# Two-block additions, the queries' factor in the keys' bound, and a query product on GpSimd, in a two-layer encoder trunk

### What is the reference?

```
def step(state, inp):                    # one chunk of 64 tokens, one direction
    q_c, k_c, v_c, g_c = inp
    b = jnp.cumsum(g_c, axis=-2)
    o_inter = jnp.einsum('bhck,bhkv->bhcv', q_c * jnp.exp(b), state)
    diff = b[:, :, :, None, :] - b[:, :, None, :, :]
    decay = jnp.exp(jnp.where(mask, diff, 0.0)) * mask_f
    scores = jnp.einsum('bhtsk,bhsk->bhts', q_c[:, :, :, None, :] * decay, k_c)
    o = o_inter + jnp.einsum('bhts,bhsv->bhtv', scores, v_c)
...
def hgrn_forget(z, lb):
    f = lb + (1.0 - lb) * jax.nn.sigmoid(z)
    log_f = jnp.log(jnp.maximum(f, F_MIN))
    k = (1.0 - lb) * jax.nn.sigmoid(-z)
    return log_f, k
...
o_gla = bidir_gla(to_heads(gq, GLA_HEADS) * (GLA_DK ** -0.5), k_gla, k_gla, ...)
o_hg = bidir_gla(to_heads(jax.nn.silu(hq), HG_HEADS) * (HG_DK ** -0.5), ...)
```

### What was edited?

The reduction of four blocks becomes one addition of two pairs in place (blocks 0 and 1 get blocks 2 and 3 added), and PE multiplies both remaining blocks with V. The queries' product of the 8-token blocks moves from VectorE to GpSimd, behind the keys' product of the same blocks; its guard factor moves into the exponential as a bias. The factor 128**-0.5 moves from Q into a second table of bounds for the keys, `LBK`. The second copy of the GLA keys is made by ScalarE.

```diff
@@ scores
-                            pe.wait_ge(diag_ready, unit + 1)
-                            pe.wait_ge(own_keys_ready, unit + 1)
+                            pe.wait_ge(own_ready, 2 * unit + 2)
@@ weighted
-                        left = [BLOCKS[:, n % 4, :]] if part == 0 else [masked_scores(n)[:, c * P:(c + 1) * P] for c in range(3)]
-                        sources = [[t], [t, t, 1 - t]][part]
+                        sources = [[t, t], [t, t, 1 - t]][part]
@@ bounded (ScalarE)
-                        fn(K[:, d, 2 + u, :], K[:, d, 2 + u, :], ACT.Copy, scale=LB[:, 2 + L, c:c + 1])
+                        fn(K[:, d, 2 + u, :], K[:, d, 2 + u, :], ACT.Copy, scale=LBK[:, L, c:c + 1])
@@ own (ScalarE)
-                    fn(decays(u, 0), decays(u, 0), ACT.Exp).then_inc(exp_ready, 1)
+                    fn(decays(u, 0), decays(u, 0), ACT.Exp, bias=LOG_SCALE[:, 0:1]).then_inc(exp_ready, 1)
@@ mixer (ScalarE), behind unit("gq", 0)
+                data(act, ("gk", 0, L))
+                fn(K[:, 1, 0:2, :], K[:, 0, 0:2, :], ACT.Copy)
@@ GpSimd
-                    if u >= 2:
-                        pool.wait_ge(query_ready, 2 * L + u // 2)
                     for i, m in enumerate(LEVELS):
                         if i == 1:
+                            x0, x1 = decays(u, 0), decays(u, 1)
                             pool.wait_ge(exp_ready, 10 * n + 3)
-                            x1 = decays(u, 1)
-                            nc.gpsimd.tensor_tensor(x1, x1, K[:, :, u, :], ALU.mult).then_inc(own_keys_ready, 1)
+                            nc.gpsimd.tensor_tensor(x1, x1, K[:, :, u, :], ALU.mult).then_inc(own_ready, 1)
+                            pool.wait_ge(exp_ready, 10 * n + 4)
+                            nc.gpsimd.tensor_tensor(x0, x0, part_of(Q, u * T, [[0, 2], [1, T]]), ALU.mult)\
+                                .then_inc(own_ready, 1)
@@ bounds (VectorE)
-                ts(LB[:, 2:4, :], LB[:, 0:2, :], -1.0, 1.0, ALU.mult, ALU.add).then_inc(lb_ready, 1)
+                link(ts(LB[:, 2:4, :], LB[:, 0:2, :], -1.0, 1.0, ALU.mult, ALU.add))
+                ts(LBK[:, :, :], LB[:, 2:4, :], float(P) ** -0.5, None, ALU.mult).then_inc(lb_ready, 1)
@@ VectorE: diagonal(u), six calls a mixer, and query(piece), two calls a mixer, are removed
-                    stt(x0, x0, SUB_SCALE, part_of(Q, u * T, [[0, 2], [1, T]]), ALU.mult, ALU.mult).then_inc(diag_ready, 1)
-                    ts(Q[:, us, :], Q[:, us, :], float(P) ** -0.5, None, ALU.mult).then_inc(query_ready, 1)
@@ add_up (VectorE)
-                    nc.vector.tensor_reduce(BLOCKS[:, n % 4, :], a[:, 0:512].rearrange("p (c n) -> p n c", c=4),
-                                            mybir.AxisListType.X, ALU.add).then_inc(summed, 1)
+                    tt(a[:, 0:256], a[:, 0:256], a[:, 256:512], ALU.add).then_inc(summed, 1)
@@ mixer (VectorE)
-                tt(K[:, 0, 0:2, :], two, roots, ALU.mult)
-                tt(K[:, 1, 0:2, :], two, roots, ALU.mult).then_inc(emptied["v"], 1)
+                tt(K[:, 0, 0:2, :], two, roots, ALU.mult).then_inc(emptied["v"], 1)
```

More of the change, by code:

```diff
@@ L228, in trunk_kernel @@
         LBX = sb("LBX", [P, 6, 8])
+        LBK = sb("LBK", [P, 2, 8])
         TOT = sb("TOT", [P, 2, 6, 4])
@@ L241, in trunk_kernel @@
         RB = sb("RB", [P, T])
-        BLOCKS = sb("BLOCKS", [P, 4, P])
         WARM = sb("WARM", [P, 3])
@@ L298, in trunk_kernel @@
         bounded_ready = sem("forget_bounded_below")
-        query_ready = sem("query_ready")
         forget_ready = sem("forget_ready")
@@ L306, in trunk_kernel @@
         exp_ready = sem("exp_ready")
-        diag_ready = sem("diag_ready")
-        own_keys_ready = sem("own_block_keys_ready")
+        own_ready = sem("own_block_operands_ready")
         decayed_ready = sem("decayed_ready")
@@ L710, in weighted @@
                             pe.wait_ge(summed, L * SUMS[-1] + SUMS[g])
-                        left = [BLOCKS[:, n % 4, :]] if part == 0 else [masked_scores(n)[:, c * P:(c + 1) * P] for c in range(3)]
-                        sources = [[t], [t, t, 1 - t]][part]
+                        sources = [[t, t], [t, t, 1 - t]][part]
                         o = head_output(head, t)
                         for c, s in enumerate(sources):
-                            last = mm(o, left[c], V[:, s, head * P:(head + 1) * P],
+                            last = mm(o, masked_scores(n)[:, c * P:(c + 1) * P], V[:, s, head * P:(head + 1) * P],
                                       start=(g in FIRST_IN_BANK and c == 0), stop=(part == 1 and c == 2),
@@ L1716, in difference @@
                            ALU.subtract).then_inc(diff_ready, 1)
-                def diagonal(u):
-                    n = L * 6 + u
-                    dve.wait_ge(exp_ready, 10 * n + 4)
-                    if u >= 2:
-                        dve.wait_ge(query_ready, 2 * L + u // 2)
-                    x0 = decays(u, 0)
-                    stt(x0, x0, SUB_SCALE, part_of(Q, u * T, [[0, 2], [1, T]]), ALU.mult, ALU.mult).then_inc(diag_ready, 1)
                 def of_bank(part, piece):
@@ L1754, in at_least @@
                     ts(G[:, :, us, :], G[:, :, us, :], F_MIN, None, ALU.max).then_inc(forget_ready, 1)
-                def query(piece):
-                    us = slice(2 + 2 * piece, 4 + 2 * piece)
-                    dve.wait_ge(col_ready, 6 * L + 3 * piece + 3)
-                    ts(Q[:, us, :], Q[:, us, :], float(P) ** -0.5, None, ALU.mult).then_inc(query_ready, 1)
                 def sums(pair):
@@ L1831, in mixer @@
                 difference(0, 2)
-                diagonal(0)
                 low(base + 7)
@@ L1851, in mixer @@
                 masks(5)
-                diagonal(1)
                 scaled("hq", 0)
@@ L1858, in mixer @@
                 difference(2, 0)
-                query(0)
                 masks(10)
@@ L1868, in mixer @@
                 masks(13)
-                diagonal(2)
                 scaled("hff", 1)
@@ L1882, in mixer @@
                 at_least(1)
-                diagonal(3)
                 low(base + 12)
@@ L1887, in mixer @@
                 difference(4, 0)
-                query(1)
                 low(base + 13)
@@ L1897, in mixer @@
                 masks(22, 23)
-                diagonal(4)
                 difference(5, 0)
@@ L1907, in mixer @@
                 masks(26)
-                diagonal(5)
                 low(base + 16)
```

### What does the profiler show before the change?

One profiled execution on the slowest core, in us unless ns is written; L12 is line 12 of the kernel. 1 busy time (PEld: TensorE's weight loads), 2 busy tenths in 40 slices (PEclk: granted clock), 3 DMA queues, 4 the chain that ended last, 5 costly groups with the idle time before them and its releaser, 6 DMA issues.

```text
span 1651.8 us, 24696 instructions
## 1 busy us (share of the span) xinstructions
PE 1605.2 (97%) x9204; PEld 1406.4 (85%) x9207; DVE 1352.9 (82%) x1248; ACT 1153.7 (70%) x1296; POOL 177.9 (11%) x172
## 2 busy tenths in 40 slices
PE   7999999999999999999999999999999999999997
PEld 7999999999998987788888888888888888888876
DVE  6999555556789967989989988988989989989975
ACT  6887543435787857777777777777777777777765
POOL 0768000000067600000000000000000000000000
PEclk9999999999999999999999999999999999999998
DMA  8324665552433447999999999999999999999970
GB/s 269 103 78 129 203 204 179 191 190 76 134 101 101 172 138 280 359 355 380 355 346 380 353 348 382 353 344 384 353 346 377 356 350 374 361 346 374 362 255 26
DMA packets 181063, 444.62 MB, mean 269 GB/s; under 512 B 10109, under 2 KB 82569, under 8 KB 181001
## 3 DMA queue, kind: packets, MB, share of 16 engines
q1 hardware_dynamic: 180704, 443.67, 75.5%
q10 hardware_dynamic: 296, 0.10, 0.0%
HBM read 442.70 MB, written 1.05 MB: 269 GB/s over the span
## 4 chain that ended last, share of the span: by engine, by line
PE 85%; DVE 7%; ACT 3%; issue 2%; POOL 2%; DMA 0%; DVEq 0%; SPq 0%; ACTq 0%; POOLq 0%
PE bank L568 26%; PE bank L570 26%; PE bank L569 26%; DVE W L1609 2%; PE bank L698 2%; PE bank L894 1%; POOL ring L1557 1%; DVE ring L1706 1%; PE bank L879 1%; ACT W L1072 1%; PE bank L715 1%; DVE hn L1788 1%; DMA ring<-in_w_in_dram 0%; PE bank L887 0%; DVE SR L1776 0%
## 5 line engine op out<-in xcount | busy, mean ns | idle before, releaser
L1609 DVE TENSOR_TENSOR W<-ring,W 128x2048 fp32r<-128x2048 f32 (+1 forms) x421 | 964.1, 2293 | 181.0 <-ACT W L1072 179.0
L1072 ACT ACTIVATE W<-ring 128x2048 fp32r<-128x2048 f32 (+1 forms) x421 | 804.3, 1912 | 338.3 <-PE bank L570 335.2
L568 PE MATMUL bank<-W,VH 128*128 128x512 f32 x896 | 352.4, 393 | 3.2 <-DVE VL L2100 2.0
L570 PE MATMUL bank<-W,VL 128*128 128x512 f32 x896 | 349.8, 390 | 0.0
L569 PE MATMUL bank<-W,VH 128*128 128x512 f32 x896 | 349.5, 390 | 0.0
L568 PE MATMUL bank<-W,HH 128*128 128x512 f32 x536 | 210.4, 393 | 0.9 <-DVE HL L2105 0.9
L570 PE MATMUL bank<-W,HL 128*128 128x512 f32 x536 | 208.8, 390 | 0.0
L569 PE MATMUL bank<-W,HH 128*128 128x512 f32 x536 | 208.7, 389 | 0.0
L568 PEld LDWEIGHTS bank<-W,VH 128*128 128x128 f32 x896 | 168.7, 188 | 38.8 <-DVE VL L2100 2.2
L570 PEld LDWEIGHTS bank<-W,VL 128*128 128x128 f32 x896 | 168.6, 188 | 35.4
L569 PEld LDWEIGHTS bank<-W,VH 128*128 128x128 f32 x896 | 168.6, 188 | 34.1
(11 more groups left out here) (278 smaller groups left out, 2280.3 us busy)
## 6 DMA issues: line engine op xcount, KB each, us to landing
ring<-in_w_exp_gate_dram SPq DMA_DIRECT2D x112, 1024.0 KB, 5.5
ring<-in_w_exp_up_dram SPq DMA_DIRECT2D x112, 1024.0 KB, 5.2
ring<-in_w_exp_down_dram SPq DMA_DIRECT2D x112, 1024.0 KB, 5.2
ring<-in_w_in_dram SPq DMA_DIRECT2D x32, 1024.0 KB, 5.6
ring<-in_w_dense_gate_dram SPq DMA_DIRECT2D x11, 1024.0 KB, 5.3
ring<-in_w_dense_up_dram SPq DMA_DIRECT2D x11, 1024.0 KB, 5.3
ring<-in_w_dense_down_dram SPq DMA_DIRECT2D x11, 1024.0 KB, 5.1
ring<-in_w_out_dram SPq DMA_DIRECT2D x8, 1024.0 KB, 5.1
```

The source lines that it names most:

```text
L568: mm(out, left[0], right[0], start=start, stop=False, skip_group_check=True)
L570: return mm(out, left[1], right[0], start=False, stop=stop, skip_group_check=True)
L1072: fn(W[:, n % SPLIT_RING, 0, at], ring[:, slot_of(n), at], ACT.Copy).then_inc(high_ready, 1)
L1609: tt(W[:, s, 1, at], ring[:, slot_of(n), at], W[:, s, 0, at].bitcast(F32), ALU.subtract).then_inc(split_ready, 1)
```

### How long did it take before?

| | |
|---|---|
| profiled execution, its time | 1653.82 us |
| its span, first to last instruction | 1651.8 us |
| PE busy | 1605.2 us (97%) |
| weight loads of PE busy | 1406.4 us (85%) |
| DVE busy | 1352.9 us (82%) |
| ACT busy | 1153.7 us (70%) |
| POOL busy | 177.9 us (11%) |
| chain that ended last | PE 85%, DVE 7%, ACT 3%, issue 2%, POOL 2% |

### Faster or slower?

The kernel needs nearly the same time, 0.31% more.

The changed kernel takes 1656.08 us (median of 11 runs, 1651.99 to 1659.74), the kernel before 1650.10 (11 runs beside them, 1647.89 to 1652.86). The ratio is 1.0031, 95% interval 1.0023 to 1.0039: **slower by about 5 us**. The forecast was 1651.3 within 1645.0 to 1656.5. The time lies in the range, near its slow end, but the likeliest case, no measurable change, didn't come. In part the range held by luck: its slow end was put there for rivals, not for the terms that then missed. In the two profiled executions, which have the same granted clock (0.989), the spans differ by 3.9 us, where the sum said 1.6.

What follows compares the result with a forecast made beforehand. TensorE, busy 97% of the span, was taken as the bound. Last scores +1.0 us in the first mixer and +0.6 in the second summed to 1.6, added to the median 1649.73: 1651.3 us, range 1645.0 to 1656.5.

Steps and rivals of the forecast that it cites:

- Additions, 0.4 us gained each: VectorE, both mixers: each addition replacing a reduction gains 0.4 us, 6.4 us a mixer.
- First scores and third group, first mixer, -0.25 us: Start of the first mixer: scores begin later, but the third group runs at 58.05 instead of 58.29 us.
- ScalarE, first mixer, +0.5 us: Last HGRN gate projection, first mixer: ScalarE takes it up at 103.45 instead of 102.94 us.
- Unit 3's scores, first mixer, +0.8 us: First mixer: GpSimd starts +0.5, gains a product (+1.3), loses a conflict (-1.0); scores come 0.8 us after 116.88.
- GpSimd sets the last scores: End of each mixer: TensorE is ready before GpSimd, whose products put the last scores at +1.0 and +0.6 us.
- The 2.32 us split wait goes: Second mixer, at 532.51 us: TensorE arrives later than the weight split is ready, so its wait disappears.
- And with it the short half-clock stretch, -1.7: Second mixer, near 532 us: the 3.41 us at half clock goes with the split wait, saving 1.7 us.
- Waits won, against 7 us of matmuls: TensorE, both mixers: waits of 10.8 us could be won, against 7 us of added matmuls.
- Its own sign of being wrong: The forecast is wrong if, among other signs, GpSimd's last product ends more than 2 us later than before.
- Relief: Rival, chance 0.18: 20 us off VectorE in the mixers ends TensorE's 10.8 us of waits; -5.5 us, 1644.2.
- GpSimd becomes the bound: Rival, chance 0.17: new products delay units 3 to 5 of both mixers; +8.7 us, or +4.4 with half hidden.
- The clock: Rival, chance 0.15: new idle time before first and unit 3's scores brings another long half-clock stretch; +5.0 us, 1654.7.

Runs made afterwards that it cites:

- e1: Kernel before with the matmul of each summed block with V issued twice, 16 matmuls more a mixer: ratio 1.0036, about +5.9 us.
- e5: Changed kernel with the query product of the 8-token blocks back on VectorE: ratio 0.9999 to the kernel before.
- e4: Kernel before with only the two-block additions and their 32 added matmuls: ratio 0.9998.
- e12: Changed kernel with matmuls on zeros in TensorE's idle time ahead of the first and unit 3's scores: ratio 1.0011 to the kernel before, median 1652.41 us.
- e2: Kernel before with only the query product of the 8-token blocks moved to GpSimd, its guard as the exponential's bias: ratio 1.0014, +2.3 us.
- e6: Changed kernel with the reductions and single matmuls back, the GpSimd product kept: ratio 1.0013 to the kernel before.
- e9: Kernel before with each reduction replaced by two VectorE additions (256 columns, then 128), still one matmul with V: ratio 1.0025.
- e3: Kernel before with only the queries' factor moved into the keys' bound and the second GLA key copy on ScalarE: ratio 1.0005.

### Why the prediction came out as it did

**The sum was too small by 3.5 us.** It had 1.6 (the last scores +1.0 and +0.6); the ratio gives +5.1. The clock's part, some 3 us in the mean of the runs, was no term of it. By starts, the last scores of the first mixer came +3.0 (162.04 against 159.01) and those of the second +2.0 (572.29 less 4.60, against 565.68), 5.0 in all where 1.6 was written. So the frame, TensorE's last scores in each mixer, was a sound one, and its terms were mis-sized. One by one:

- *Additions, 0.4 us gained each:* 0.632 us against 1.070, 0.44 gained. This held. *Matmuls, 7 us:* e1 measured +5.9 for them, with 1.4 us of waits less. This held.
- *First scores and third group, first mixer, -0.25 us:* 58.10 against 58.29, -0.19. This held. *Second mixer:* 466.32 less 4.60 is 461.72, where 462.5 was forecast, +1.1 instead of +1.9. The third group, the term of the sum, started at 468.38, less 4.60 is 463.78: +0.4 instead of +0.95. The mechanism was as told, GpSimd's keys there waiting out the split.
- *ScalarE, first mixer, +0.5 us:* this missed.'s 102.94 became 104.26, +1.3. The forecast had the removed scaling give back a us. But ScalarE was late before the projection came: it waited 1.68 us for VectorE's level 32 differences of unit 2 and started their exponentials at 96.83 instead of 95.50. Half of that is TensorE, for which a mask ahead of them waited (94.90 against 94.26), half are GpSimd's products beside them (1.43 us for two differences, 0.75 before). In the second mixer +2.0 was forecast and +2.1 came (514.59 less 4.60, against 507.87).
- *Unit 3's scores, first mixer, +0.8 us:* this missed; 118.67 against 116.88 is +1.8. GpSimd started the keys' product 1.2 us later (112.17 against 111.00), where +0.5 was forecast, behind ScalarE. And its queue grew by 0.8 us, where 0.3 was forecast: from the start of the keys' product to the end of the level 16 queries 5.63 us before (111.00 to 116.63), 6.40 now (112.17 to 118.57). Which instruction waits for the split is new: the product's 3.33 us instead of 2.78 for a level 16 query product. Second mixer: +3.2 forecast, +3.7 came.
- *GpSimd sets the last scores:* this missed in both mixers. TensorE now waits for it only 0.23 and 0.24 us; without that it would have been ready 3.5 us later than before in the first (161.81 against 158.34), where 159.4 was written. Of these 2.4 us too many, 1.0 is unit 3's scores, 0.24 a new wait at 154.24, and the largest term left out is the 1.12 us wait for a split at 136.89. It wasn't there before, and isn't in e5, and VectorE, relieved on paper, came late to it: it started that split at 133.92, behind an addition and four differences that took 1.50 and 2.51 us beside GpSimd's products (0.43 and 1.42 undisturbed). In the second mixer TensorE was ready at 567.45 (572.05 less 4.60) instead of 565.2: 1.7 us are the stretch of the next point, 0.5 unit 3's scores.
- *The 2.32 us split wait goes:* it did. *And with it the short half-clock stretch, -1.7:* this missed. A 1.94 us wait at 528.99 stood just ahead of a stretch of the same length at 529.85. That alone is more than the 1.4 us between +0.6 and +2.0.
- *Waits won, against 7 us of matmuls:* and the earlier trace rows held 10.8 us; 8.9 are left without ScalarE's 0.6. Only 1.9 us came back, where a sum of +1.6 needed 5.4. The step that missed most is thus the overlap: masks and splits did come earlier, but the scores then waited for GpSimd.
- *Its own sign of being wrong:* GpSimd's last product was to end no more than 2 us later. It ended 3.0 us later in both mixers (161.99 against 158.96, and 572.23 less 4.60 against 564.63).

**The rivals.** *Relief* didn't come: e4 is relief alone, and it just pays its own matmuls; beside the new product VectorE's differences took 11.5 us back. *GpSimd becomes the bound*, at half hidden +4.4, names the place and the part responsible (e5 takes the whole loss away) but not the spot: its price was to fall on units 4 and 5, and it fell on unit 3 and through it on the waits and the clock. *The clock* was right that idle time moves to new places, but more stretches inside the mixers didn't follow in the profiled execution: before and after have 37.4 and 37.0 us at half clock over the whole span, and three stretches each in the mixers, 17.1 us. Over the runs the granted clock did fall, 0.9921 to 0.9904, and e12 shows that it is tied to the idle time. Over the runs the loss is a mixture: about 2 us of rest, about 3 of clock.

The chances were set too much on the forecast's own sum. But for the first scores of the second mixer its missed terms lay on the same side: the stretch at half clock and the waits for VectorE were counted as gains in full, and what stood in their place wasn't priced.

The Trainium skill ("SBUF — State Buffer", Who interferes with whom) has tensor_reduce on trn2 outside the contention of VectorE and GpSimd. The runs agree. The reductions take 1070 ns in the kernel before, 1076 in e2 and 1074 in e6, with GpSimd's extra products beside them, while two-operand additions go from 0.43 us undisturbed to 592 in the mean of e4 and 632 with the extra products. That fits e9, where replacing a reduction by two additions won nothing.

The Trainium skill ("GPSIMD Engine Reference", 4.1 Engine selection) keeps products of two inputs on VectorE. e2 and e5 agree: moving 12 of them over costs 2.3 to 5.2 us, though VectorE is busy 82% and GpSimd 11% of the span.

**Left open.** e3's clock part, +2.0 us with no rest to match, has no stretch in its trace that explains it, and as a mean over 12 runs it is more than the listed clock's coarse step would make. Whether the product would be free behind level 16 instead of ahead of it wasn't tried, so that its place in the queue is what costs is read from the traces and not shown by a run. What the product costs as a whole is shown (e2, e5).

### What carries over to other kernels?

Where VectorE and GpSimd take turns, count a moved instruction as a turn, not by its length: ask which long instruction of the other engine it will wait out, and who is queued behind it. Look also at instructions that you didn't change: they can take back what was saved, as the 72 differences did here. In a queue ahead of the work that releases the bounding engine, a product costs more than the busy share of a nearly idle engine suggests. Work taken off the bounding engine is worth nothing where another engine sets when it may start. Test parts on top of each other, not only alone, since they share the same waits.

### What did the hardware show beyond the forecast?

- A narrower instruction under contention is hardly cheaper: 512 ns in the mean for 128x128 and 549 for 128x256, side by side in e9, where 290 and 430 ns are the undisturbed durations.
- Small matmuls on zeros in TensorE's idle time made a kernel faster by 3.3 us: granted clock 0.9904 to 0.9940.
- Equal runs of one kernel differ by the clock: of the changed kernel's runs the fastest, 1651.99 us, had 0.994, the slowest, 1659.74 us, 0.988.
